# Two encoder layers on one core: full-height products first, half-height products last, within each group of attention scores

**Trace summary.** How to read it: one execution, slowest core, us unless ns; L and a number is a source line. 1 busy time by engine, 2 the same in 40 slices (tenths; PEclk the granted TensorE clock), 3 DMA queues, 4 the chain that set the end, 5 groups by cost and what they waited for, 6 DMA issues and landing times.

```text
span 1881.5 us, 31990 instructions
## 1 busy us (share of the span) xinstructions
PE 1803.4 (96%) x12801; PEld 1672.0 (89%) x12801; DVE 1344.3 (71%) x1265; ACT 1025.5 (55%) x1027; POOL 37.4 (2%) x73
## 2 busy tenths in 40 slices
PE   6999999999899999889999999999999999999996
PEld 6788998999788799889989999899899899898995
DVE  4555647444575466578888788888888888887886
ACT  4343443443334334356676667667676676666663
POOL 3000000000000000000000000000000000000000
PEclk9899999999898999979999999999999999999998
DMA  8342544655453345639999999999899999999993
GB/s 250 113 135 91 172 142 155 196 185 179 129 181 117 100 138 162 202 111 359 318 340 360 317 341 364 318 339 362 297 361 318 341 361 316 343 359 318 332 360 126
DMA packets 365521, 470.67 MB, mean 250 GB/s; under 512 B 9666, under 2 KB 331300, under 8 KB 365460
## 3 DMA queue, kind: packets, MB, share of 16 engines
q1 hardware_dynamic: 363124, 462.03, 73.4%
q0 software_dynamic: 2336, 7.78, 1.5%
HBM read 468.60 MB, written 1.06 MB: 250 GB/s over the span
## 4 chain that ended last, share of the span: by engine, by line
PE 86%; DVE 5%; DMA 3%; ACT 3%; issue 2%; SPq 1%; POOL 0%; DVEq 0%; ACTq 0%
PE PS L725 25%; PE PS L726 25%; PE PS L727 25%; DMA R1a_flat<-in_moe_w_dram 3%; PE PS L721 2%; DVE SPL L1613 2%; PE PS L1244 1%; PE PS L917 1%; ACT SPH L1339 1%; PE PS L1015 1%; PE PS L964 1%; PE PS L1003 1%; PE PS L935 0%; DVE st L1820 0%; PE PS L950 0%
## 5 line engine op out<-in xcount | busy, mean ns | idle before, releaser
L725 PE MATMUL PS<-SPH,XGH 128*128 128x256 f32 x1344 | 388.1, 289 | 1.6 <-issue 0.8
L727 PE MATMUL PS<-SPH,XGL 128*128 128x256 f32 x1344 | 381.0, 283 | 0.0
L726 PE MATMUL PS<-SPL,XGH 128*128 128x256 f32 x1344 | 381.0, 283 | 0.0
L1613 DVE TENSOR_TENSOR SPL<-RAW,SPH 128x2048 fp32r<-128x2048 f32 (+2 forms) x105 | 233.9, 2230 | 158.2 <-ACT SPH L1339 157.8
L725 PEld LDWEIGHTS PS<-SPH,XGH 128*128 128x128 f32 x1344 | 258.0, 192 | 8.9 <-issue 2.7
L726 PEld LDWEIGHTS PS<-SPL,XGH 128*128 128x128 f32 x1344 | 258.3, 192 | 5.7 <-issue 1.7
L727 PEld LDWEIGHTS PS<-SPH,XGL 128*128 128x128 f32 x1344 | 258.2, 192 | 0.0
L1339 ACT ACTIVATE SPH<-RAW 128x2048 fp32r<-128x2048 f32 (+2 forms) x105 | 195.4, 1864 | 86.5 <-PE PS L727 77.1
L725 PE MATMUL PS<-XTH,SPH 128*128 128x256 f32 x816 | 235.0, 288 | 2.7 <-DVE XTL L1613 1.4
L726 PE MATMUL PS<-XTL,SPH 128*128 128x256 f32 x816 | 233.0, 286 | 0.0
L727 PE MATMUL PS<-XTH,SPL 128*128 128x256 f32 x816 | 232.8, 285 | 0.0
(11 more groups left out here) (259 smaller groups left out, 4140.5 us busy)
## 6 DMA issues: line engine op xcount, KB each, us to landing
R1a_flat<-in_moe_w_dram SPq DMA_DIRECT2D x56, 1024.0 KB, 7.4
R3a_flat<-in_moe_w_dram SPq DMA_DIRECT2D x56, 1024.0 KB, 9.8
R1b_flat<-in_moe_w_dram SPq DMA_DIRECT2D x56, 1024.0 KB, 7.3
R3b<-in_moe_w_dram SPq DMA_DIRECT2D x56, 1024.0 KB, 9.7
R2a<-in_moe_w_dram SPq DMA_DIRECT2D x56, 1024.0 KB, 5.2
R2b<-in_moe_w_dram SPq DMA_DIRECT2D x56, 1024.0 KB, 5.2
RAW<-in_ffn_w_dram SPq DMA_DIRECT2D x33, 1024.0 KB, 5.2
RAW<-in_w_in_dram SPq DMA_DIRECT2D x28, 1024.0 KB, 5.2
```

What stands on the lines that cost most here:

```text
L725: mm(dst, wh, xh, start=start, stop=False)
L726: mm(dst, wh, xl, start=False, stop=False)
L727: return mm(dst, wl, xh, start=False, stop=stop)
L1613: return v.tensor_tensor(dst, src, hi, ALU.subtract)
```

**Old kernel.**

| quantity | value |
|---|---|
| median of 3 runs | 1885.35 us (1885.23 to 1887.1) |
| profiled execution, first to last instruction (span) | 1881.5 us |
| PE busy | 1803.4 us (96%) |
| PEld busy | 1672.0 us (89%) |
| DVE busy | 1344.3 us (71%) |
| ACT busy | 1025.5 us (55%) |
| mean granted TensorE clock | 0.975 |
| DMA | 470.67 MB, mean 250 GB/s |

**Patch.** In each of the groups A, B and C all products with contraction 128 come first, and then all products of Q and K. The count, size and operands of the products stay the same. The `start` flag moves to the first product that goes to each PSUM bank, and the `stop` flag to the last one of each bank. The semaphore that releases DVE is still on the last product of a group. scores_x (cross-attention) and index_dots are untouched, and so are all other engines.

```diff
-                for i in range(2 * H_A):
-                    h, m = i // 2, i % 2
-                    r = slice(64 * m, 64 * m + 64)
-                    S = score(group, m * H_A + h)
-                    mm(S, QK[r, M_QA + h, b * P:(b + 1) * P], QK[r, M_KA + h, 0:n],
-                       start=True, stop=False)
-                    last = mm(S, slopeI[:, 2 * h, :], dist[:, 2 * P - n:], start=False, stop=True)
+                for h in range(H_A):
+                    for m in range(2):
+                        mm(score(group, m * H_A + h), slopeI[:, 2 * h, :], dist[:, 2 * P - n:],
+                           start=(h % 2 == 0 if b == 1 else h == 0), stop=False)
+                for h in range(H_A):
+                    for m in range(2):
+                        r = slice(64 * m, 64 * m + 64)
+                        last = mm(score(group, m * H_A + h), QK[r, M_QA + h, b * P:(b + 1) * P],
+                                  QK[r, M_KA + h, 0:n], start=False, stop=(h % 2 == 1 if b == 1 else h == H_A - 1))
                 made(last)
...
                 for h in range(H_B):
                     S = score(group, place(h, H_B))
+                    for k in range(b + 1):
+                        mm(S[:, k * P:(k + 1) * P], HK[:, b - k, h, :], flip8[:], start=(h < 2 and k == 0), stop=False)
+                    mm(S[:, b * P:n], idenb[:], maskB[:], start=False, stop=False)
+                for h in range(H_B):
                     r = slice(64 * (h % 2), 64 * (h % 2) + 64)
-                    mm(S, QK[r, M_QB + h // 2, b * P:(b + 1) * P], QK[r, M_KB + h // 2, 0:n],
-                       start=True, stop=False)
-                    for k in range(b + 1):
-                        mm(S[:, k * P:(k + 1) * P], HK[:, b - k, h, :], flip8[:], start=False, stop=False)
-                    last = mm(S[:, b * P:n], idenb[:], maskB[:], start=False, stop=True)
+                    last = mm(score(group, place(h, H_B)), QK[r, M_QB + h // 2, b * P:(b + 1) * P],
+                              QK[r, M_KB + h // 2, 0:n], start=False, stop=(h > 1))
                 made(last)
...
                 for h in range(H_C):
                     S = score(group, place(h, H_C))
+                    mm(S, slopeI[:, 2 * h + 1, :], dist[:, 2 * P - n:], start=(h < 2), stop=False)
+                    mm(S, idenb[:], chosen_keys, start=False, stop=False)
+                for h in range(H_C):
                     r = slice(64 * (h % 2), 64 * (h % 2) + 64)
-                    mm(S, QK[r, M_QC + h // 2, b * P:(b + 1) * P], QK[r, M_KC + h // 2, 0:n],
-                       start=True, stop=False)
-                    mm(S, slopeI[:, 2 * h + 1, :], dist[:, 2 * P - n:], start=False, stop=False)
-                    last = mm(S, idenb[:], chosen_keys, start=False, stop=True)
+                    last = mm(score(group, place(h, H_C)), QK[r, M_QC + h // 2, b * P:(b + 1) * P],
+                              QK[r, M_KC + h // 2, 0:n], start=False, stop=(h > 1))
                 made(last)
```

**After the run.** The edit saved 2.2% of the run time.

The changed kernel takes 1843.82 us (median of 4 runs, 1841.61 to 1844.71) against 1885.29 us (4 runs, 1884.91 to 1887.1) on the same chip. The ratio is 0.978, with a 95% interval of 0.9767 to 0.9792. That is 41.5 us less; forecast were 40.0 us less and a time of 1845.3. The profiled execution has a span of 1839.9 us against 1881.5, with a mean granted clock of 0.985 against 0.975.

A forecast was written before the change was run, and what follows sets the result against it. PE was taken to bound the kernel. Savings in A, its half-clock tail, B and C, 20.0 us per layer, took the profiled 1881.5 us to 1841.5; with the median's 3.85 us offset, 1845.3, range 1840 to 1852.

The forecast's parts named there:

- The bound: PE holds 86% of the chain of waits, so products taken out of it shorten the program one for one.
- Round trips: Switching between half- and full-height products costs 0.3 us in A and C, 0.4 in B; 32 per layer become 6.
- Overlap of the halves: Upper- and lower-half Q·K products run beside each other: 0.109 us at 256 columns, 0.055 at 128.
- entries: Cost of 0.2 us on going into a half-height run, taken off the indexer's 2.82 us.
- the first rival: Halves do not overlap in A, B and C: 5.0 us more per layer, 10 in all, 1855 us; chance 0.07.
- The run of slopes: Full-height slope products in A: 8 × 0.07 us in A0 and 8 × 0.12 in A1, together 1.5.
- The other figure weighed: About 81 ns per 128-column matmul instead of 0.07 us: 0.3 us more per layer, 0.6 in all; not used.
- The clock: Fall to half clock in group A disappears; the rival that it falls anyway: 6.4 us more, 1852 us, chance 0.12.
- the tail: Half-clock stretch of dense work just behind group A: 1.5 us saved in layer 0, 1.4 in layer 1.
- most of 9.7: Of A's 12.2 us saving, about 2.5 were round trips at full clock and most of the rest half clock.
- What could be late next: ACT and DVE work on piece VB behind A has 5 us to spare; give-back 0, up to 3 us per layer.
- Offset of the median: The median lies 3.85 us above the profiled execution, taken as unchanged: 1841.5 becomes 1845.3 us.

The follow-up runs named there:

- a_only: Kernel before with only group A regrouped, B and C map by map: 1856.44 us, 27.0 less than before, ratio 0.9858.
- bc_only: Kernel before with only groups B and C regrouped, A map by map: 1870.24 us, 13.3 less than before, ratio 0.9931.
- mirror: Changed kernel with Q·K first and full-height products last in A1 and C: 1839.91 us, ratio to before 0.9776.
- pairs: Kernel before with a head's two maps together in group A, two Q·K then two slope products: 1860.61 us, ratio 0.9884.
- same_half: Changed kernel with every Q·K product of A, B and C on the upper 64 partitions: 1853.57 us, ratio to before 0.9848.
- extra_more: Kernel before with four more slope products ahead of each map of A0, two in A1: 1877.58 us, ratio 0.9976.
- extra: Kernel before with one more slope product ahead of each map of group A: 1890.07 us, ratio 1.0035.
- after2: Changed kernel timed again, unaltered, beside other follow-up runs: 1842.22 us, ratio to before 0.9784.
- blocks: Changed kernel with A's Q·K products in blocks of two maps per half, four matmuls each: 1842.47 us, ratio to before 0.9782.
- one_half: Changed kernel with each group's Q·K products all in the upper half first, then the lower: 1844.68 us, ratio to before 0.98.

**Why the prediction was right.**

- **The bound.** PE's products in the groups came out of the time one for one. a_only and bc_only add up to the whole within what can be measured.
- **Round trips.** Forecast 0.3 us in A and C and 0.4 in B; removing three with mirror gave 0.35 each, and pairs shows 0.28. The 0.4 for a trip to B's float32 products was not tested by itself.
- **Overlap of the halves.** Forecast from the earlier trace rows: 2.62 us for Q·K of A without its entries. Measured: the two blocks hold PE for 1.10 + 1.92 = 3.02 us, which is 2.62 and two entries of 0.2. Accumulating onto banks that full-height products had just written costs nothing more that can be seen. Here the two halves always write different banks, and they run beside each other. That different row tiles cannot access one bank at once, as the Trainium skill, page "TensorEngine Tiling (Array Packing)", section "Gotcha 1: PSUM Pressure", says, no run here shows: halves that share a bank were not tried. The price of no overlap, 10 us in the first rival, was measured by same_half as 11.3 between the medians and 10.4 in the groups.
- **The run of slopes.** Eight products of 128 columns hold PE for 0.53 us in A0, 0.07 each, and eight of 256 for 0.98, 0.12 each, with the way back from half height in it. The other figure weighed, some 81 ns from the Trainium skill, page "TensorE: Matmul & The Clock Gate", section "Back-to-back issue gap", does not hold for these bfloat16 products. The distance from L952 to L953 was the right row to price them.
- **The clock.** Right that it would hold in the changed A: 1.00 throughout. extra_more shows that its fall had been a cost of its own: about 7.1 us per layer with the tail, 14 of the 41.5 us. In A alone it is 5.6 us; the prediction had said most of 9.7. The other 6.8 us that A saved per layer are the overlap of the halves (2.6, same_half) and 14 round trips (3.9 at 0.28), which makes 6.5. What holds the clock stays open. It fell in A with one or two bfloat16 products per lone half-height one (before, extra). It stayed up in the profiled executions of pairs, of the changed kernel, and of extra_more with five per map in A0 and three in A1. In same_half it stayed up as well, over blocks of 1.98 and 3.64 us in which one half of the array works alone. So neither lone half-height products nor the alternation brings it down by itself. The argument that C alternates as well and stays at full clock was weak, since extra gave A that pattern and the clock fell. In the changed kernel the question does not arise, since the alternation map by map is gone, so the forecast was not harmed.
- **What could be late next.** The high part of piece VB ended at 73.46 us, forecast 73.8, and the low part at 75.79, forecast 76.1; PE came to it at 81.7, forecast 81.7.

```profile
71.51 1.95 ACT L1343 ACTIVATE SPH<-RAW 128x2048 fp32r<-128x2048 f32 x1
```

```profile
73.50 2.29 DVE L1617 TENSOR_TENSOR SPL<-RAW,SPH 128x2048 fp32r<-128x2048 f32 x1 [0.80 <-ACT SPH L1343]
```

The wait of the earlier trace rows for the copy of VA0 is still there, 0.73 us, so that no gain was given back:

```profile
115.56 0.63 PE L721 MATMUL PS<-iden,E 128*128 128x128 f32 x4 [0.73 <-ACT VN L1405]
```

The first product of the experts' gather (L1160, now L1164) begins at 773.00 us instead of 814.88, so 41.9 us of the gain exist before the gather, and all but 0.3 of them are there at the end.

- **Offset of the median.** The median stood 3.85 us above the profiled span before and stands 3.92 above it after. That the two agree is luck. The changed kernel's profiled execution took 1841.61 us, 1.7 above its own span, and every execution on record with both numbers has 1.7 to 1.9. The other 2.2 us are there because it was the fastest of the four. In after2 the median is 1.2 us above the profiled span, and with mirror 1.5 below it. Only the 1.7 can be carried over; the rest is scatter.

Where the terms were off: A was forecast at 4.7 us and took 4.53, B1 with C1 was 5.4 against 5.37. In the table that is 0.3 us. The rest of the 1.5 us by which the forecast was too high lies outside the groups, where it had no term and where executions of one kernel differ as much.

**What to carry to other kernels.**

Sort small products by the height they use of the array, and let the two halves take turns in the half-height run: a round trip between heights cost 0.28 to 0.35 us here, as much as three bfloat16 products of 256 columns, and lone halves run at half the rate of paired ones. Read the granted clock and the number of matmuls in a window beside PE's busy share, since PE was 100% busy while A took 3.7 times as long as in the new order. Price a new order by a stretch of the same trace that already has it; the indexer's products gave the new Q·K time to the hundredth.

**What was not expected.**

- The halves need not alternate one by one. The matmuls of the other half start while about three of this half are still queued, so blocks of four matmuls overlap almost wholly (blocks: 4.74 us for A against 4.53), and one crossing in 16 saves about 0.75 us (the Q·K of A1 holds PE for 2.89 us in one_half and 3.64 in same_half).
- Adding 48 products per layer made the kernel 6 us faster (extra_more), and adding 16 made it 7.5 us slower (extra). Between them lies whether A keeps 2.4 GHz.
- Single stretches at 0.50 come and go between executions outside the groups. The profiled execution of mirror has one at 155.3 to 158.7 us that the changed kernel's has not:

```profile
155.30:158.70 3.40, 3.40 (x19) 3.40 (x19) 1.88 (x3) 2.40 (x2) 0.00 (x0) 0.53 0.00 0
```

It held 19 matmuls at a busy share of 1, where full clock would have held about 28. The missing nine at 0.12 us each make about 1.1 us. The runs of one kernel differ by a few us, and their mean clock goes with it: the kernel before beside a_only took 1880.9 us at 0.977 and 1885.7 at 0.974. Such stretches are likely why mirror's span (1841.4) does not show the 2.1 us that its groups gained, against 1841.0 in after2.
